# A two-part model block: where the 1/rms is spread, the order of the token combinations, where a bank is emptied between the weight sums, and when GpSimd splits the output weights

## What was changed

Four edits in the FFNs:

- `norm_spread` moves from behind unit 0 to between its k steps 6 and 7.
- Token combinations: the one that reads only SBUF (t3) is made second instead of last, before `gate_late(1)`, and split first; the order of the others follows. ScalarE's order follows too.
- In `sums`, `keep_u2` runs after the second of the four weight sums instead of after the fourth. In the last unit `f_lows` are dealt out anew around keep_m15 and up_second.
- GpSimd splits both first output chunks before it multiplies the last tile of f.

```diff
@@ -735,8 +735,8 @@
                 if n in (3, 6):
                     split(size, 0, chunk, plain, 0)
+                    split(size, 0, chunk, plain, 1)
                     product(0, "ffn1" if n == 3 else "ffn2", FT - 2, 1)
-                    split(size, 0, chunk, plain, 1)
@@ -1186,11 +1186,12 @@
                 take_high(chunk + 3)
-                gate_late(1)
-                for n_, (halves, bank) in enumerate(((t1, 4), (t2, 6), (t4, 4), (t3, 6))):
-                    act.wait_ge(tmp_ready, SPLIT0[f"tok{ffn_ + 1}"] + (2, 3, 3, 4)[n_])
+                for n_, (halves, bank) in enumerate(((t3, 6), (t1, 4), (t2, 6), (t4, 4))):
+                    act.wait_ge(tmp_ready, SPLIT0[f"tok{ffn_ + 1}"] + (2, 2, 4, 4)[n_])
                     nc.scalar.activation(halves[0].rearrange("p (b a) c -> p b (a c)", b=2), ps[:, bank:bank + 2],
                                          ACT.Copy).then_inc(high_ready, 1)
+                    if n_ == 1:
+                        gate_late(1)
@@ -1427,6 +1428,10 @@
                 first_steps(moving, low0, range(KT - 2))
                 if sums_of is not None:
                     norm_sums(sums_of)
+                    first_steps(moving, low0, range(KT - 2, KT - 1))
+                    norm_spread(sums_of)
+                    first_steps(moving, low0, range(KT - 1, KT))
+                    return
                 first_steps(moving, low0, range(KT - 2, KT))
@@ -1918,7 +1923,6 @@
                 first_feature_unit(unit, chunk, (xh, xl), SPLIT0[f"norm{n}"], n)
-                norm_spread(n)
                 claim(0, unit, 1)
@@ -2569,7 +2573,7 @@
-                def sums(i, c, u, first=False):
+                def sums(i, c, u, first=False, between=()):
@@ -2580,6 +2584,8 @@
                     nc.vector.tensor_tensor(ps[:, 4], a21, a22, ALU.add).then_inc(s_sums, 1)
                     nc.vector.tensor_tensor(ps[:, 6], a11, a21, ALU.subtract)
+                    if between:
+                        keep_u2(*between)
                     dve.wait_ge(s_sums, i * 6 + (3 * n_ + 1))
                     nc.vector.tensor_tensor(ps[:, 5], ps[:, 4], a11, ALU.subtract).then_inc(s_sums, 1)
@@ -2655,19 +2661,19 @@
                 nc.vector.tensor_tensor(t_bank(4), quarter(1, 1), quarter(1, 0), ALU.subtract).then_inc(tmp_ready, 1)
+                nc.vector.tensor_tensor(t_bank(6), quarter(0, 1), quarter(1, 1), ALU.subtract).then_inc(tmp_ready, 1)
                 gate_late(1)
-                dve.wait_ge(tmp_ready, tok0 + 1)
+                low_t(0, t3, 6)
+                up_late(1)
+                dve.wait_ge(high_ready, tok0 + 2)
+                dve.wait_ge(low_ready, tok0 + 1)
                 nc.vector.tensor_tensor(t_bank(6), quarter(0, 1), t_bank(4), ALU.subtract).then_inc(tmp_ready, 1)
-                up_late(1)
-                low_t(0, t1, 4)
-                dve.wait_ge(tmp_ready, tok0 + 2)
-                dve.wait_ge(low_ready, tok0 + 1)
+                low_t(1, t1, 4)
+                dve.wait_ge(tmp_ready, tok0 + 3)
+                dve.wait_ge(low_ready, tok0 + 2)
                 nc.vector.tensor_tensor(t_bank(4), quarter(0, 0), t_bank(6), ALU.subtract).then_inc(tmp_ready, 1)
-                low_t(1, t2, 6)
-                dve.wait_ge(low_ready, tok0 + 2)
-                nc.vector.tensor_tensor(t_bank(6), quarter(0, 1), quarter(1, 1), ALU.subtract).then_inc(tmp_ready, 1)
-                low_t(2, t4, 4)
-                low_t(3, t3, 6)
+                low_t(2, t2, 6)
+                low_t(3, t4, 4)
                 sums(0, STD, 0, first=True)
@@ -2679,8 +2685,7 @@
-                    sums(i, *nxt)
-                    keep_u2(i, c, u, first)
+                    sums(i, *nxt, between=(i, c, u, first))
                     first_low(i, *nxt)
@@ -2695,11 +2700,11 @@
                 keep_u2(0, FT - 2, 1)
-                f_lows(range(0, 2))
+                f_lows(range(0, 1))
                 keep_m15(0, FT - 2, 1)
-                f_lows(range(2, 4))
+                f_lows(range(1, 3))
                 up_second(0, FT - 2, 1)
-                f_lows(range(4, 6))
+                f_lows(range(3, 6))
                 gate_second(0, FT - 2, 1)
```

## What the kernel has to compute

```python
def rmsnorm(x, g):
    x32 = x.astype(jnp.float32)
    y = x32 * lax.rsqrt(jnp.mean(x32 * x32, axis=-1, keepdims=True) + EPS)
    return y.astype(x.dtype) * g

def swiglu(h, w_in, w_out):
    gate, up = jnp.split(h @ w_in, 2, axis=-1)
    return (jax.nn.silu(gate) * up) @ w_out

x = x + 0.5 * swiglu(rmsnorm(x, ffn1_norm[l]), ffn1_w_in[l], ffn1_w_out[l])
```

## The kernel as it stood

| | |
|---|---|
| median of 3 runs | 1722.51 us |
| profiled execution, its own time | 1723.04 us |
| its span, first to last instruction | 1721.3 us |
| TensorE busy | 1693.5 us (98%) |
| VectorE busy | 954.4 us (55%) |
| ScalarE busy | 736.5 us (43%) |
| GpSimd busy | 769.7 us (45%) |
| mean granted TensorE clock | 0.998 of full speed |

### Its profile

The page is one execution under the profiler, slowest core; times in us unless marked ns, Lnnn a source line. Parts: engine busy times, 40 slices in busy tenths (PEclk is TensorE's granted clock), DMA queues, the critical chain, the costliest instruction groups (busy, mean ns, idle before and its releaser), DMA issues.

```text
span 1721.3 us, 25382 instructions
## 1 busy us (share of the span) xinstructions
PE 1693.5 (98%) x9725; PEld 1447.8 (84%) x9725; DVE 954.4 (55%) x1277; ACT 736.5 (43%) x1027; POOL 769.7 (45%) x366
## 2 busy tenths in 40 slices
PE   7999999999999999999999999999999999999998
PEld 5677788777788899998889888888888889999887
DVE  5645765655766787776320634641113587777412
ACT  4445773644573544445333322332222444445323
POOL 1342635242225545554444444444444445555552
PEclk9999999999999999999999999999999999999999
DMA  9614215112113223222333322222222222332222
GB/s 364 236 56 165 74 50 220 63 60 98 50 50 109 90 99 118 97 90 85 101 100 114 107 91 96 98 98 94 93 92 87 98 98 98 106 114 75 92 93 83
DMA packets 35062, 180.88 MB, mean 105 GB/s; under 512 B 4487, under 2 KB 6669, under 8 KB 19373
## 3 DMA queue, kind: packets, MB, share of 16 engines
q1 hardware_dynamic: 30876, 166.09, 27.0%
q10 hardware_dynamic: 4112, 13.80, 2.2%
HBM read 177.78 MB, written 2.10 MB: 104 GB/s over the span
## 4 chain that ended last, share of the span: by engine, by line
PE 83%; DVE 6%; issue 5%; POOL 3%; ACT 1%; SPq 1%; DMA 1%; POOLq 0%; DVEq 0%; ACTq 0%
PE ps L1352 20%; PE ps L1354 20%; PE ps L1353 20%; PE ps L1650 3%; PE ps L1652 3%; PE ps L1651 3%; POOL wl_both L659 3%; PE ps L1414 1%; PE ps L1419 1%; PE ps L1415 1%; PE ps L1717 1%; PE ps L1691 1%; DVE fl L2645 1%; SPq L566 1%; DMA ada_w<-w_ada 1%
## 5 line engine op out<-in xcount | busy, mean ns | idle before, releaser
L659 POOL TENSOR_TENSOR wl_both<-raw_both,wh_both 128x1024 fp32r<-128x1024 f32 (+1 forms) x184 | 424.0, 2325 | 501.5 <-ACT wh_both L793 497.4
L1352 PE MATMUL ps<-xh,wh_both 128*128 128x512 f32 (+1 forms) x880 | 315.4, 358 | 1.2 <-POOL wl_both L681 1.2
L1354 PE MATMUL ps<-xh,wl_both 128*128 128x512 f32 (+1 forms) x880 | 312.1, 355 | 0.0
L1353 PE MATMUL ps<-xl,wh_both 128*128 128x512 f32 (+1 forms) x880 | 312.1, 355 | 0.0
L793 ACT ACTIVATE wh_both<-raw_both 128x2048 fp32r<-128x2048 f32 x91 | 174.2, 1914 | 318.0 <-PE ps L1354 308.1
L681 POOL TENSOR_TENSOR wl_both<-raw_both,wh_both 128x1024 fp32r<-128x1024 f32 x46 | 114.2, 2498 | 206.8 <-ACT wh_both L947 137.9
L1352 PEld LDWEIGHTS ps<-xh,wh_both 128*128 128x128 f32 x880 | 166.4, 189 | 31.7 <-issue 7.9
L1354 PEld LDWEIGHTS ps<-xh,wl_both 128*128 128x128 f32 x880 | 166.4, 189 | 23.4
L1353 PEld LDWEIGHTS ps<-xl,wh_both 128*128 128x128 f32 x880 | 166.5, 189 | 22.1
L702 POOL TENSOR_TENSOR wl_both<-raw_both,wh_both 128x1024 fp32r<-128x1024 f32 x72 | 148.8, 2089 | 19.4 <-ACT wh_both L1145 19.4
L1352 PE MATMUL ps<-fh,wh_both 128*128 128x512 f32 (+1 forms) x374 | 141.4, 378 | 1.6 <-POOL wl_both L659 1.5
(11 more groups left out here) (361 smaller groups left out, 3998.9 us busy)
## 6 DMA issues: line engine op xcount, KB each, us to landing
raw_both<-ffn_in_stream SPq DMA_DIRECT2D x44, 1024.0 KB, 4.8
raw_both<-mixer_stream SPq DMA_DIRECT2D x40, 1024.0 KB, 4.8
raw_both<-layer_stream SPq DMA_DIRECT2D x36, 1024.0 KB, 5.6
raw_both<-ffn_out_stream SPq DMA_DIRECT2D x32, 704.0 KB, 4.0
ada_w<-w_ada SPq DMA_DIRECT2D x16, 512.0 KB, 11.4
ada_late<-w_ada ACTq DMA_DIRECT2D x16, 512.0 KB, 5.0
gate_w<-w_ada ACTq DMA_DIRECT2D x4, 1024.0 KB, 12.9
next_w<-w_ada SPq DMA_DIRECT2D x7, 512.0 KB, 9.1
```

Of the source, the lines that this page charges most:

```text
L659: last = nc.gpsimd.tensor_tensor(wl[u][:, cols], raw[u][:, cols], wh[u][:, cols].bitcast(F32), ALU.subtract)
L1352: nc.tensor.matmul(bank_ap, w0, x0, start=first, stop=False, skip_group_check=goes_on)
L1353: nc.tensor.matmul(bank_ap, w0, x1, start=False, stop=False, skip_group_check=goes_on)
L1354: return nc.tensor.matmul(bank_ap, w1, x0, start=False, stop=last, skip_group_check=goes_on)
```

## Forecast, written ahead of the run

TensorE, busy 98% of the span, was taken as the bound. Steady units +17.9, start with first unit +1.9 and stage end -1.6 sum to +18.2 us: 1740.7 us, range 1730 to 1745.

## Timing with the edit

Change in run time: +0.89%.

The changed kernel takes 1737.98 us (median, 1737.75 to 1738.14) beside 1722.45 for the kernel before: ratio 1.0089, 95% interval 1.0074 to 1.0104, +15.5 us. The span grew from 1721.3 to 1736.4.

A forecast was written before the change was run, and what follows sets the result against it.

The forecast's parts named there:

- The steady units: Seven-product stage, 32 steady units: moved keep_u2 lengthens VectorE's chain to up_second, 0.56 us each, +17.9 us.
- keep_u2's place: Steady unit, VectorE: keep_u2's own time from its start to the next instruction's, 0.34 us added to the chain.
- the slack less the refill: Steady unit, PE's last block: 0.14 us of slack behind up_second, against 0.10 for the first matmul after a wait.
- The wait: Steady unit, VectorE: moved keep_u2 must wait for PE's second block, 0.26 us added to the chain.
- Rival 4: Steady units: keep_u2 late only by itself, never waiting for PE, 0.30 us a unit; 1732.4 us, chance 0.08.
- The first unit: First seven-product unit: keep_u2's 1.89 us stall moves to the next two blocks; last block 0.34 later plus the start's shift.
- The start: Token combinations before the stage: weight sums start 0.97 us later; with the first unit's delay, +1.9 us together.
- goes first: Second token combination: GpSimd's split, already asking, runs ahead of it, so it starts at 586.10 instead of 583.70.
- Rival 1: Second token combination: port free, GpSimd second; start gives -1.54 and -2.23 instead of +1.9; 1735.0 us, chance 0.13.
- The spread: norm_spread inside the first chunk: no PE wait at it; first token combination about 0.60 us earlier, at 582.63.
- The end: Stage end: reordered low halves and earlier GpSimd split save PE 0.8 us for each FFN, -1.6 us.
- rival 3: Unit 4 of both FFNs: new short waits bring back the slow clock, 1.5 us; up to 1744, chance 0.08.

The follow-up runs named there:

- `dummy_op`: Kernel before, keep_u2 unmoved, plus an unused 256-column VectorE instruction between the second and third weight sums: 1733.11 us, ratio 1.0060.
- `between_only`: Kernel before with keep_u2 moved between the weight sums and nothing else: 1738.49 us, ratio 1.0093.
- `between_first`: `spread_tail` with keep_u2 between the weight sums in the first seven-product unit only: 1720.65 us, ratio 0.9986.
- `first_unit`: `spread_tail` with, in the first seven-product unit only, keep_u2 between the sums, keep_m15 before first_low and up_second before other_lows: 1716.74 us, ratio 0.9966.
- `spread_only`: Kernel before with norm_spread inside the first chunk and nothing else: 1722.92 us, ratio 0.9998.
- `spread_tail`: Kernel before with norm_spread inside the first chunk and the new end of the stage: 1721.30 us, ratio 0.9989.
- `between_even`: Kernel before with keep_u2 moved between the weight sums only in every second steady unit: 1730.47 us, ratio 1.0046.
- `no_between`: Changed kernel with keep_u2 back behind the fourth weight sum, the other three edits kept: 1722.83 us, ratio 1.0001 against the kernel before.
- `token_only`: Kernel before with the new order of the token combinations and nothing else: 1726.32 us, ratio 1.0019.
- `token_halves`: `token_only` with the first two combinations each made in two VectorE instructions of 512 columns: 1726.10 us, ratio 1.0018 against the kernel before.
- `tail_only`: Kernel before with GpSimd's two splits ahead of the product and f's low halves dealt out anew, nothing else: 1721.45 us, ratio 0.9994.
- `dummy_small`: Kernel before, keep_u2 unmoved, plus an unused 32-column VectorE instruction between the second and third weight sums: 1724.42 us, ratio 1.0006.

## Review

### Why the prediction was right, and where it was not

**The steady units: right mechanism, a term too large.** 32 x 0.47 = 15.0 instead of 17.9. Of the step's three numbers keep_u2's place (0.34) and the slack less the refill (0.14 - 0.10) hold by `dummy_op`. The wait was mis-sized: I took keep_u2's earliest start as 3.18 us after the unit's start, from the last unit. The two steady units of an FFN that stand outside the loop, as that one does, have it so: their seventh blocks wait 0.29, not 0.20, and come 10.63 apart, the 0.55 longer turn that was forecast:

```profile
1581.46 0.39 PE L1353 MATMUL ps<-tok,wh_both 128*128 128x256 f32 x1 [0.20 <-DVE act_u L2630]
...
1592.09 0.39 PE L1353 MATMUL ps<-tok,wh_both 128*128 128x256 f32 x1 [0.29 <-DVE act_u L2630]
```

In the 14 units of the loop it starts 3.08 after (638.74 to 641.82). That is 0.10 x 28 = 2.8 us, the whole miss of 2.9. I took a time from an unrolled copy for the loop; why the loop's wait ends 0.10 sooner was not tried. Rival 4, no wait at all, goes by `dummy_op` beside `between_only`: 10.2 and 15.5 us, whose intervals just touch, and 10.35 and 10.53 a loop unit in the traces (the changed kernel's for the second), which decide it.

**The first unit: right, and cleanly.** The stall did move to keep_m15 (1.3) and up_second (0.7), as `between_first` shows too. In `between_only`, where the stage starts as before, the unit's seventh block comes 0.32 later from `norm_r` in FFN2; 0.34 was forecast.

**The start: 0.97 forecast, 0.85 seen at the third weight sum and at the wait for the low halves, for wrong reasons. That the two lie close is luck.** The step that failed is "goes first": GpSimd's waiting split did not go ahead of the second combination, which ran at its plain 1.23. That alone would have made the sums 1.42 earlier. Two things that the layout left out took it back: ScalarE's half of t2 waits for the t4 combination (1.09; the old order's idle time of 2.63 us on ScalarE ahead of that half was in the trace), and the first weight sums meet GpSimd's split (another 1.09). The first sum itself, which I had 0.97 later, starts 0.24 earlier. Rival 1 had the port right and the time wrong, since it relied on the same layout.

**The spread: its own step right, its worth not.** The first combination came at 582.55 after taking off the 0.21 by which this trace runs late, forecast 582.63. Alone it gains nothing: the next unit's first sum meets a GpSimd split whose start follows TensorE, and behind the longer wait for keep_u2 the clock falls in FFN2 too. No step of mine asked for either.

**The end: -0.91 for each FFN, forecast -0.8**, with 0.51 us of wait at the third chunk: the "next split" that I named as what holds TensorE back, without a size of its own.

**The clock (rival 3).** It did not fall in the first units of the changed kernel, whose longest wait there is 1.33 us, where 1.89 stood before.

**Signs and sums.** Of the signs, the 0.2 us of idle time ahead of keep_u2 that PE ends shows only in the four steady units outside the loops (0.17); in the loop the same wait is hidden. Two sums of mine don't come out of their own terms. With no slack at all a unit would cost 0.60 + 0.10 = 0.70, so 22.4 us and not 19.5. And rival 1's -1.54 should be -1.42 + 0.34 = -1.08, which makes it 1736.0 and not 1735.0. Neither changes the forecast.

### What to carry to other kernels

An instruction that sits inside another engine's wait is free only there; moved, it costs its place less what little the chain has to spare, on every turn of the loop. Before moving anything in a loop that its bottleneck engine runs without idle time, find the last thing that each of that engine's blocks waits for and its distance: here 0.14 us, 1.4% of a turn, was all there was, about 0.04 of it free, and overrunning it cost 0.9% of the kernel. A stall at the start of a pipeline is best taken in its own unrolled copy, and all the way down its chain, as `first_unit` does; and with a VectorE instruction that reads both inputs from SBUF, look at which GpSimd instruction it will meet at its new time.

### What the runs showed of the hardware

A GpSimd instruction and a VectorE instruction with both inputs in SBUF exclude one another for their whole length, and who comes second is not told by the start times alone. The split that asked at 584.33 waited until four VectorE instructions of 0.69 were through (4.50 us where it needs 2.40), though three of them started after it; in the steady units the same engine's product goes in between two weight sums (1.80 for 0.70), in every unit shown. The Trainium skill (SBUF — State Buffer, section "Who interferes with whom") says that issue order decides who blocks. The exclusion agrees with these rows. The order fits the product, which starts before the second sum does (1568.56 and 1568.79), and doesn't fit the four halves, as far as the recorded starts tell it.

The granted clock fell to 1.2 GHz for 3.4 us behind a 1.89 us wait in one FFN and not behind the same wait in the other; in the profile of `spread_only`, with 2.22 us in each, it fell in both, and with the waits of `first_unit` (0.90) in neither. The stretch around the first seven-product unit of each FFN, PE busy (x), granted clock, DMA share and GB/s, of `spread_only`:

```profile
605.00:620.00 15.00, 12.78 (x95) 0.89 0.20 71
1405.00:1420.00 15.00, 12.78 (x94) 0.89 0.21 71
```

and of `first_unit`:

```profile
605.00:620.00 15.00, 14.10 (x116) 1.00 0.20 71
1400.00:1415.00 15.00, 14.10 (x116) 1.00 0.24 90
```

A mean of 0.89 over 15 us is 3.4 us at half speed. All 14 profiles have two such places, and they sort by the longest wait of TensorE in that unit. Behind 2.22 us (`spread_only`, `spread_tail`, `dummy_op`) the clock fell in 6 of 6. Behind 1.88 to 1.98 us (the kernel before, `between_even`, `no_between`, `token_only`, `token_halves`, `tail_only`, `dummy_small`) it fell in 7 of 14, and there the same kernel can have it in one FFN and not in the other. Where no wait was over 1.33 us (the changed kernel, `between_only`, `between_first`, `first_unit`) it fell in 0 of 8. What decides between 1.88 and 1.98 stays open.

What a fall costs can be read too. In rows, up_second's start to the seventh block's start is 0.47 us at full speed (1414.38 to 1414.85), and 0.95 and 1.17 in the two FFNs of `spread_tail`: 1.2 us in all. In medians, of the 33 executions of the kernel before the four with a mean clock of 1.000 take 1722.3 us and the nine with 0.997 take 1724.0. All 11 executions of `spread_tail` have 0.997 or 0.998, and all of `between_first` and `first_unit` 0.999 or 1.000. So of the 4.6 us between `spread_tail` and `first_unit` about 1.2 are the clock's by this estimate, and the rest is the new order's.
